# Hybrid decoder layer: FFN gate chunks as 17 rows, FFN inputs made over three periods, weight loads moved and w_down split in three

### What is the reference?

```python
def _modulate(x, shift, scale):
    return _layer_norm(x) * (1 + scale) + shift
def _ffn(h, w_gate, w_up, w_down):
    return (jax.nn.silu(h @ w_gate) * (h @ w_up)) @ w_down
def _post(x, f, gate, g, b):
    return _layer_norm(ALPHA * x + gate * f, g, b)
def _adaln(c, w_ada, b_ada):                       # six parts: shift, scale, gate of mixer and of FFN
    mod = jax.nn.silu(c) @ w_ada + b_ada
    return jnp.split(mod[:, None, :], 6, axis=-1)
# for the prompt (one row of c) and for the samples (one row of c for each 8 rows of x):
mp = _adaln(c_prompt, w_ada[l], b_ada[l])
q, k, v, u, gv = _project(_modulate(yp, mp[0], mp[1]), w_in[l], pos_p, sgu_ln_g[l], sgu_ln_b[l])
mix = jnp.concatenate([_attn_prompt(q, k, v, attn_sinks[l]),       # window 128
                       _sgu_prompt(u, gv, w_s[l], b_s[l])], axis=-1) @ w_o[l]
yp = _post(yp, mix, mp[2], ln1_g[l], ln1_b[l])
yp = _post(yp, _ffn(_modulate(yp, mp[3], mp[4]), w_gate[l], w_up[l], w_down[l]),
           mp[5], ln2_g[l], ln2_b[l])
```

### What was edited?

- The FFN gate's chunks are multiplied with the 17 rows of c as they are (eight matmuls for a chunk instead of 16). VectorE adds the bias into rows 0 to 16 and 32 to 48 of a staging tile, SyncE stores them to HBM, and after the mixer reads them back, the prompt's row spread over 128 partitions and each sample's row to its eight.
- An FFN input's statistics, normalisation and transposes are now in three periods in a row (11, 12, 13 for the first; 13, 14, 15; 15, 16, 17), where the normalisation and transposes were both in the period after the statistics. The normalisation stands later in ScalarE's period, the statistics earlier in VectorE's.
- The weights of gate and up are issued from period 10 instead of 12, and at the end of GpSimd's period instead of its beginning.
- w_down comes in three parts instead of two: eight blocks before the second piece of w_up, six after it, eight at the end.

```diff
-PREP = {13: 0, 15: 1, 16: 2}
-PREP_FOR = {q: p for p, q in PREP.items()}
+STAT_IN = {11: 0, 13: 1, 15: 2}
+NORM_IN = {12: 0, 14: 1, 16: 2}
+TURN_IN = {13: 0, 15: 1, 17: 2}
...
 for _c in range(12):
-    _n += 2 if _c // 2 in (2, 5) else 1
+    _n += 2 if _c // 2 == 2 else 1
     ADA_NO[_c] = _n
...
+    g2d = nc.dram_tensor("g2d", [17, D], F32, kind="Internal").ap()
     x1d = nc.dram_tensor("x1d", [NQ * 128, D], F32, kind="Internal").ap()
...
         wd_sb = W2[:].rearrange("p (f n) -> p f n", f=NF)
-        WD = [(0, 14), (14, NF)]
+        WD = [(0, 8), (8, 14), (14, NF)]
...
         wsTs_sb = WA.take(1024, BF16).rearrange("p (h t) -> p h t", h=8)
-        badaT_sb = WA.take(48)
         posb = WA.take(18)
...
         rt = RH.take(320).rearrange("p (a b) -> p a b", a=4)
+        badaT_sb = RH.take(48)
         assert RH.at <= NF * 384
...
         d_y = [sem("d_y%d" % n) for n in range(2)]
+        d_g2d, d_gate = sem("d_g2d"), sem("d_gate")
         d_wga, d_wua = sem("d_wga"), sem("d_wua")
...
         d_wub = [sem("d_wub%d" % n) for n in range(3)]
-        d_wd = [sem("d_wd%d" % n) for n in range(2)]
+        d_wd = [sem("d_wd%d" % n) for n in range(3)]
...
-            return {4: (5, 4), 5: (2, 3)}.get(c, (7, 5))
+            return {4: (5, 4), 5: (2, 3)}[c]
...
                 e.dma_start(out=res[q % 2], in_=x1d[q * 128:(q + 1) * 128, :]).then_inc(d_res[q % 2], 16)
+            def store_gate(c):
+                cols = slice((c % 2) * 512, (c % 2) * 512 + 512)
+                e.wait_ge(s_ada, ADA_NO[c])
+                r = 32 * (c - 10)
+                e.dma_start(out=g2d[:, cols], in_=mtmp[r:r + 17, :]).then_inc(d_g2d, 16)
+            def spread_gate():
+                e.wait_ge(d_g2d, 32)
+                e.dma_start(out=gate2[:], in_=g2d[0:1, :].broadcast_to([128, D])).then_inc(d_gate, 16)
+                e.wait_ge(s_txr, SMP)
+                for t in range(8):
+                    e.dma_start(out=gate_s[t:128:8, :], in_=g2d[1:17, :]).then_inc(d_gate, 16)
...
             for p in range(1, NPOS + 2):
+                if p in STAT_IN:
+                    load_xa(STAT_IN[p])
                 if NXB <= p + 2 < NPOS:
                     load_x(p + 2)
-                if p + 1 == PREP_FOR[0]:
-                    load_xa(0)
-                if p + 1 == PREP_FOR[2]:
-                    load_xa(2)
                 if p == NPOS:
...
                     store_x1(p - 3)
-                if p == PREP_FOR[0] + 1:
-                    load_xa(1)
+                for c in ADA_IN.get(p, ()):
+                    if c // 2 == 5:
+                        store_gate(c)
                 if p == SMP:
...
             load_res(1)
+            spread_gate()
...
                     load_ada(p + 4)
-                if p == 12:
-                    e.wait_ge(s_tsg, SMP)
-                    load_half(wga, w_gate, 0, d_wga)
-                if p == 13:
-                    load_half(wua, w_up, 0, d_wua)
-                if p == 14:
-                    e.wait_ge(s_adamm, ADA_NO[11])
-                    load_piece(wgb, w_gate, 0, d_wgb)
-                    load_piece(wub, w_up, 0, d_wub)
-                    load_piece(wgb, w_gate, 1, d_wgb)
                 if p == NPOS:
...
                     load_piece(wub, w_up, 1, d_wub)
+                    load_down(*WD[1], d_wd[1])
                 if mixed(a):
...
                     terms_x(p + 2)
-                if p in PREP:
-                    terms_h2(PREP[p])
+                if p in STAT_IN:
+                    terms_h2(STAT_IN[p])
+                if p == 10:
+                    e.wait_ge(s_tsg, SMP)
+                    load_half(wga, w_gate, 0, d_wga)
+                if p == 11:
+                    load_half(wua, w_up, 0, d_wua)
+                if p == 12:
+                    e.wait_ge(s_adamm, ADA_NO[10])
+                    load_piece(wgb, w_gate, 0, d_wgb)
+                    load_piece(wub, w_up, 0, d_wub)
+                if p == 13:
+                    e.wait_ge(s_adamm, ADA_NO[11])
+                    load_piece(wgb, w_gate, 1, d_wgb)
...
             e.wait_ge(s_wo, 2 * NQ)
-            load_down(*WD[1], d_wd[1])
+            load_down(*WD[2], d_wd[2])
...
         def pe_program(e):
-            def ada_gate(c, p):
+            def ada_gate(c):
...
                 for n, grp in enumerate((1, 0)):
-                    if c // 2 == 5:
-                        e.wait_ge(s_ada, ADA_NO[c - 1] - (c % 2 if n == 0 else 0))
-                        if n:
-                            e.wait_ge(s_gl, p)
                     for k in range(8):
...
                     ins.then_inc(s_adamm, 1)
+            def ada_rows(c, b):
+                wa = ring[c % NSLOT].rearrange("p (k n) -> p k n", k=8)
+                e.wait_ge(d_ring[c % NSLOT], 16 * (c // NSLOT + 1))
+                for k in range(8):
+                    ins = e.matmul(out=bank(b)[0:17, :], lhsT=siluT[:, k, :], rhs=wa[:, k, :], start=(k == 0), stop=(k == 7))
+                ins.then_inc(s_adamm, 1)
...
                         e.wait_ge(s_gl, p - 1)
-                        if p - 1 in ADA_IN:
-                            e.wait_ge(s_ada, ADA_NO[ADA_IN[p - 1][-1]])
                 elif p > 1:
...
                     e.wait_ge(d_mask, 32)
-                if p - 1 in PREP:
-                    e.wait_ge(s_h2d, PREP[p - 1] + 1)
+                if p in TURN_IN:
+                    e.wait_ge(s_h2d, TURN_IN[p] + 1)
                 t = tile_of(p)
...
-                    c = ADA_IN[p + 1][-1]
-                    e.wait_ge(s_ada, ADA_NO[c] - (1 if c // 2 in (2, 5) else 0))
+                    e.wait_ge(s_ada, ADA_NO[ADA_IN[p + 1][-1]])
                 if p + 1 in KEYS_IN:
...
                     e.wait_ge(s_ex, 2 * (p - 1))
-                    ada_gate(4, p)
-                    ada_gate(5, p)
+                    ada_gate(4)
+                    ada_gate(5)
                     e.wait_ge(s_ada, ADA_NO[5])
...
                     for c in ADA_IN.get(p, ()):
-                        if c // 2 in (2, 5):
-                            ada_gate(c, p)
+                        if c // 2 == 5:
+                            ada_rows(c, 7)
                         else:
...
                         transpose_cache(KEYS_IN[p])
-                    if p - 1 in PREP:
-                        transpose_h2(PREP[p - 1])
+                    if p in TURN_IN:
+                        transpose_h2(TURN_IN[p])
                 if p - 1 == SMP:
...
                     copy_vector(3)
-                if p - 1 in PREP:
-                    norm_h2(PREP[p - 1])
                 if mixed(p - 2) and early and p - 1 != SMP:
...
                     copy_cache_t(KEYS_IN[p])
+                if p in NORM_IN:
+                    norm_h2(NORM_IN[p])
                 if early:
...
                 before = ADA_NO[c - 1] if c else 0
-                if c // 2 in (2, 5):
+                if c // 2 == 2:
                     cols = slice((c % 2) * 512, (c % 2) * 512 + 512)
-                    gate = gate1 if c // 2 == 2 else gate2
-                    if c // 2 == 2:
-                        e.wait_ge(s_vec, 4)
-                    else:
-                        e.wait_ge(d_bg2, 16)
-                    if c // 2 == 5:
-                        e.wait_ge(s_txr, SMP)
-                    for n, (b, dst) in enumerate(zip(gate_banks(c), (gate_s, gate))):
+                    e.wait_ge(s_vec, 4)
+                    for n, (b, dst) in enumerate(zip(gate_banks(c), (gate_s, gate1))):
...
                             e.wait_ge(s_ada, before + 1)
-                        e.tensor_tensor(out=dst[:, cols], in0=bank(b), in1=gate[:, cols], op=ALU.add).then_inc(s_ada, 1)
+                        e.tensor_tensor(out=dst[:, cols], in0=bank(b), in1=gate1[:, cols], op=ALU.add).then_inc(s_ada, 1)
+                elif c // 2 == 5:
+                    cols = slice((c % 2) * 512, (c % 2) * 512 + 512)
+                    e.wait_ge(d_bg2, 16)
+                    e.wait_ge(s_adamm, before + 1)
+                    r = 32 * (c - 10)
+                    e.tensor_tensor(out=mtmp[r:r + 17, :], in0=bank(7)[0:17, :], in1=gate2[0:17, cols], op=ALU.add).then_inc(s_ada, 1)
                 else:
...
                 e.wait_ge(s_dn, q + 1)
+                if q == 0:
+                    e.wait_ge(d_gate, 9 * 16)
                 own.done(e.tensor_tensor(out=f_, in0=f_, in1=(gate_s if q == SQ else gate2)[:], op=ALU.mult))
...
                 for c in ADA_IN.get(p, ()):
-                    if c // 2 != 5:
-                        ada(c)
+                    ada(c)
                 if early:
                     gate_stats(p)
-                if p - 1 in PREP:
-                    evac_h2(PREP[p - 1])
+                if p in TURN_IN:
+                    evac_h2(TURN_IN[p])
+                if p in STAT_IN:
+                    stats_h2(STAT_IN[p])
                 if p == 1:
...
                     gating_weights(wsTs_sb, 1, d_wsTs, s_wss)
```

(5 more changed lines are left out.)

### What did one profiled run look like?

One profiled execution on the slowest core, in us unless ns is written; L12 is line 12 of the kernel. 1 busy time (PEld: TensorE's weight loads), 2 busy tenths in 40 slices (PEclk: granted clock), 3 DMA queues, 4 the chain that ended last, 5 costly groups with the idle time before them and its releaser, 6 DMA issues.

```text
span 858.7 us, 15464 instructions; the slowest of 8 cores (846.8 to 858.7 us)
## 1 busy us (share of the span) xinstructions
PE 766.8 (89%) x5174; PEld 434.7 (51%) x5227; DVE 428.1 (50%) x910; ACT 336.2 (39%) x582; POOL 257.7 (30%) x351
## 2 busy tenths in 40 slices
PE   0267889988899788998999999999999999999995
PEld 0223445544555454554546654665466546655872
DVE  3321477767767677523364426532753175316416
ACT  2135669888878788422103300340034103310210
POOL 1404267768676667620010001000100010001001
PEclk9997999999999899999999999999999999999998
DMA  9999949991349991999232002300230023001201
GB/s 150 157 175 190 149 81 190 195 187 57 112 114 190 212 183 53 187 220 184 44 137 85 1 1 109 113 2 1 96 126 2 1 78 119 1 1 74 75 2 49
DMA packets 48871, 87.98 MB, mean 102 GB/s; under 512 B 9477, under 2 KB 29925, under 8 KB 48762
## 3 DMA queue, kind: packets, MB, share of 16 engines
q0 software_dynamic: 33888, 37.62, 31.1%
q1 hardware_dynamic: 14906, 49.37, 17.3%
HBM read 106.25 MB, written 20.32 MB: 147 GB/s over the span
## 4 chain that ended last, share of the span: by engine, by line
PE 61%; DMA 12%; issue 8%; DVE 7%; POOL 7%; ACT 4%; DVEq 0%; SPq 0%; POOLq 0%; ACTq 0%
PE ps L983 18%; PE ps L960 17%; PE ps L956 17%; DMA RX<-w_up 4%; DMA W<-w_in 3%; PE ps L758 3%; DMA RX<-xp 2%; PE ps L921 2%; PE ps L728 2%; DMA expsink<-sinks 1%; DMA RX<-xs 1%; POOL rstd L556 1%; POOL RX L594 1%; POOL RH L606 1%; DVE RX L1486 1%
## 5 line engine op out<-in xcount | busy, mean ns | idle before, releaser
L1230 ACT ACTIVATE sg<-ps 128x384 f32<-128x384 f32 (+1 forms) x132 | 62.2, 472 | 332.8 <-PE ps L956 332.8
L1507 DVE TENSOR_TENSOR RH<-sg,ps 128x384 bf16<-128x384 f32 (+1 forms) x132 | 70.0, 531 | 176.3 <-PE ps L960 137.2
L983 PE MATMUL ps<-W,RH 128*128 128x512 bf16 x688 | 151.1, 379 | 0.8
L758 PE MATMUL ps<-W,RH 128*128 128x512 bf16 (+1 forms) x532 | 114.0, 363 | 7.2 <-POOL RH L625 1.5
L983 PEld LDWEIGHTS ps<-W,RH 128*128 128x128 bf16 x704 | 69.0, 98 | 82.2
L554 POOL TENSOR_SCALAR rsP<-mvP 128x1 f32<-128x1 f32 x17 | 13.6, 798 | 292.0 <-DVE mvP L1316 285.7
L956 PE MATMUL ps<-RH,RX 128*128 128x384 bf16 (+1 forms) x528 | 91.9, 317 | 4.1 <-DMA RX<-w_up 3.6
L960 PE MATMUL ps<-RH,RX 128*128 128x384 bf16 (+1 forms) x528 | 93.2, 320 | 0.0
L956 PE MATMUL ps<-RH,WA 128*128 128x384 bf16 (+1 forms) x528 | 91.9, 317 | 0.1
L960 PE MATMUL ps<-RH,WA 128*128 128x384 bf16 (+1 forms) x528 | 91.9, 317 | 0.0
L758 PEld LDWEIGHTS ps<-W,RH 128*128 128x128 bf16 x552 | 53.2, 100 | 58.5 <-issue 15.8
(11 more groups left out here) (176 smaller groups left out, 981.2 us busy)
## 6 DMA issues: line engine op xcount, KB each, us to landing
RX<-w_ada POOLq DMA_DIRECT2D x12, 1024.0 KB, 24.7
RR<-x1d SPq DMA_DIRECT2D x24, 512.0 KB, 4.1
x1d<-RX SPq DMA_DIRECT2D x17, 512.0 KB, 7.4
yp<-RR SPq DMA_DIRECT2D x15, 512.0 KB, 2.7
RX<-xp SPq DMA_DIRECT2D x12, 512.0 KB, 7.2
xa<-x1d SPq DMA_DIRECT2D x10, 512.0 KB, 5.3
W<-w_down POOLq DMA_DIRECT2D x1, 3584.0 KB, 35.1
WA<-w_gate POOLq DMA_DIRECT2D x1, 2816.0 KB, 29.3
```

Source lines behind the costliest of these rows:

```text
L758: ins = e.matmul(out=out[:, 0:w], lhsT=hT[:, k, :], rhs=w_in_sb[:, k, c0:c0 + w], start=(k == 0), stop=(k == 7))
L983: ins = e.matmul(out=bank(b + half), lhsT=hidT[:, f, t * 128:(t + 1) * 128], rhs=wd_sb[:, f, half * 512:(half + 1) * 512], start=(f == 0), ...
L1230: e.activation(out=sg[:, (f % 2) * 384:(f % 2) * 384 + N], in_=bank(2 * (f % 2))[:, 0:N], func=AF.Silu).then_inc(s_si, 1)
L1507: e.tensor_tensor(out=hidT[:, f, 0:N], in0=sg[:, (f % 2) * 384:(f % 2) * 384 + N], in1=bank(2 * (f % 2) + 1)[:, 0:N], op=ALU.mult).then_in ...
```

### How fast was the old version?

| what | us |
|---|---|
| time, median of 3 | 860.42 (860.35 to 862.93) |
| the profiled execution | 860.25 |
| span of its slowest core (core 2) | 858.7 |
| spans of the eight cores | 857.2, 854.9, 858.7, 846.8, 857.3, 848.6, 855.8, 851.4 |
| TensorE busy, core 2 | 766.8 (89% of the span) |
| VectorE, ScalarE, GpSimd busy | 428.1, 336.2, 257.7 |
| TensorE busy in 60 to 400 us | 298.4 of 340 |
| TensorE busy in 400 to 560 us | 159.7 of 160 |

### What did the forecast say?

TensorE was taken to set the time, losing only its waits and a clock dip; 3.6 + 5 + 1 + 2.3 - 1 + 3.6 + 1.5 - 2 = 14 us, counted as 12, gave 848.5 us, range 842 to 856.

### What happened to the run time?

The edit cost 0.85% of the run time.

The changed kernel takes 869.34 us (median of four, 867.38 to 870.21) where the kernel before takes 861.47 us: the ratio is 1.0085, with a 95% interval of 1.007 to 1.0099. It is slower by about 7.3 us by this ratio (the medians are 7.9 us apart). Some executions ran longer, with the cores of one die at a lower granted clock; the ratios leave these out, the medians beside them in the experiments do not. In the profiled executions core 0 is the slowest now (868.7 us; core 2 with 858.7 us before), and the mean of the eight spans went from 853.8 to 862.7 us.

What follows compares the result with a forecast made beforehand.

Steps and rivals of the forecast that it cites:

- all bytes of w_down still stand before w_up's third piece: FFN weights: all the bytes still precede the third pieces, wanted 5 us sooner, so 2 us of new wait.
- The gain from the order of w_down: w_up's second piece: six fourteenths of w_down moves behind it, removing its 3.6 us wait and about 1.5 us of low clock.
- Gate chunks with half the matmuls: FFN gate on TensorE: 17 rows need eight matmuls instead of 16, so two chunks save 2 x 1.8 = 3.6 us.
- Waits on the rotation and the gelu: Mixer periods: FFN inputs over three periods, weight issues last, give back 5 of 6.1 us (rotation 4.4, gelu 1.7).
- The clock dip: Mixer output projection: with a shorter gap before it, full clock instead of 5.29 us, saving 2 to 2.5 us with neighbours.
- The wait of the scores: Mixer, scores waiting 4.6 us for the turned input: about 3.5 stays behind VectorE's eight evacuations, 1 us comes back.
- The norm ahead of the gelu of u: Mixer: the normalisation now standing ahead of the gelu of u gives back (loses) about 1 us.
- Its way to slower: Periods 13 and 15: VectorE falls behind, early weights hold up x loads, late periods stretch, 864 us; slower at 0.04.
- weights from period 10 alone bring nothing: Early issue of gate and up weights: no gain by itself, since no wait on the first halves is seen.

### Why the change made the kernel slower, and where the prediction failed

The prediction said 848.5 us, 12 us faster, with a chance of 0.9; the kernel became 7.3 us slower (ratio 1.0085). It had the direction wrong and no term for the largest cost.

**The main cause is the read-back of the gate.** The change makes the gate as 17 rows, stores them to HBM and reads them back spread over the partitions: 1 MB that the kernel before did not move. It is issued some 24 us after the first gate block of the FFN, when the 16 DMA engines are full (mean busy share 1.04 from 373 to 395 us and 1.11 from 395 to 415 us, on the slowest core) with the last weights, which TensorE is about to need. In the mean of the cores the time from the first gate block to the end rose from 511.0 to 516.9 us. TensorE waited up to 8.4 us for w_up's last piece, plus 2.6 us for its next 16 matmuls at low clock (2.72 + 2.76 us where such groups of eight take 1.46 each).

With the read-back alone moved behind that piece, the piece landed 24.8 us after its issue instead of 31.1 (mean of the cores), the stretch took 511.7 us, and the kernel was as fast as before (ratio 1.0004). With the weights of gate and up issued two periods later the stretch took 515.3 us, 511.8 with the read-back behind w_up's last piece as well, and 510.1 with it behind all of the weights. So the read-back's place costs 5.2 us with the early weights, and 3.5 us (behind w_up) to 5.2 us (behind everything) with the later ones, out of 5.9 us lost in this stretch. Three kernels that have the same transfers there took 515.3 to 516.9 us, which is how far such a mean can be trusted. The read-back took 18.8 us beside the weights and 3.4 us alone (its 512 KB transfer), and was first needed some 60 us after its issue.

The Trainium skill, "DMA: Bandwidth & Descriptors", section "Issuing engines are not separate DMA queues", says that transfers issued by SyncE and by GpSimd run on the same 16 DMA engines and interleave. The trace agrees: read-back and weights are on different queues, and each landed later beside the other (18.8 us against 3.4, 31.1 against 24.8).

**The prediction left this traffic out.** Its step was: all bytes of w_down still stand before w_up's third piece, which is wanted 5 us sooner, so a new wait of 2 us. The mechanism was right, the wait moved from the second piece to the third, but its size was 8.4 us on the slowest core and 5.7 in the mean of the cores. The sum counted the bytes of one queue, the weights', and not those of the other, which the same change had filled.

**The gain from the order of w_down was mis-sized too.** It was booked at 3.6 us of wait and 1.5 us of low clock. With w_down put back into two parts, TensorE waited 3.4 to 9.7 us for the second piece on seven cores and the time from the first gate block to the end was 515.9 us, nearly the changed kernel's 516.9. With all waits for w_up and w_down gone but 0.2 us on one core, it was 510.1, only 0.9 us below the kernel before. Two things made the gain small. The wait was 3.6 us on the slowest core before, but 2.5 us in the mean of the cores, and none on one. And another wait grew, for which the forecast had no term: the transposes of the fourth FFN input, made within the first blocks of the FFN, stood 0.9 us in the mean for their normalisation before, 2.5 us in the changed kernel and 2.6 us in the kernel with 510.1 us. The terms of this normalisation stand in GpSimd's queue behind the issues of the last weights, which wait until the last x1 tile is stored. Of the 1.6 us, 1.2 go away with w_down in two parts; that its extra issue and its bytes delay this store is likely, but was not tested alone.

**The mixer gave nothing where 10.9 us were booked.** From period 12 to the first gate block it took 95.2 us before and 95.8 after.

- Gate chunks with half the matmuls: 3.6 us forecast, 2 x (3.61 - 1.90) = 3.4 us measured. This step held.
- Waits on the rotation and the gelu, 5 us forecast from spreading the FFN inputs and issuing weights last: this is the step of the mixer that failed. The 1.7 us wait on the gelu went, and period 14 did shrink, from 19.3 to 14.8 us. Most of that goes with the three weight issues that no longer stand in this period: with the FFN inputs' old schedule, the early weights and the gate's 17 rows it took 15.8 us. But period 13 grew from 17.6 to 23.9 us and took it all. VectorE stood 5.8 us for the second FFN input and 3.2 us for an x tile, loads that took 17.8 and 20.7 us. With the weights issued two periods later the same loads took 5.5 and 4.7 us and the period 16.7 us, with the same work on VectorE. With the FFN inputs' old schedule and the early weights it took 20.8 us. So the early weights cost 7.2 us in this period; 3.1 us of that come only with the FFN input's load in the same period, queued ahead of the x tile.
- The clock dip, 2.3 us forecast: not removed but moved. Before, the granted clock was 0.77 of 2.4 GHz in the mean from 283 to 298 us on the slowest core, after waits of 1.7 us each; after the change it was again 0.77 in the same stretch, behind waits of 3.9 and 3.7 us. Both dips stand behind waits of TensorE, though not every wait brought one: before, at 319.9 us, matmuls behind a wait of 2.3 us ran at full clock. By the Trainium skill, "TensorE: Matmul & The Clock Gate", section "What's actually happening", the low clock is the state at rest and activity releases it. The two dips agree with that.
- The wait of the scores, 1 us forecast: 1.0 us came back in the mean of the cores (4.25 to 3.25 us), 1.7 us from the slowest core before to the slowest after (4.6 to 2.9). This step held.
- The norm ahead of the gelu of u, 1 us given back by forecast: the wait of the x transposes for that gelu rose from 1.7 to 3.7 us on the slowest core (seven waits each) and from 1.7 to 4.3 us in the mean. With the FFN inputs' old schedule it was 1.7 us again. The mechanism was right and its size too small, by half or more.

**What the forecast had seen.** Its way to slower was VectorE falling behind in periods 13 and 15 with x loads held up by early weights, at 864 us. Period 13 went that way, for the transfers and not for VectorE's own work, and period 15 did not (15.3 us in both kernels). But it had no word on the gate's read-back, which costs more. That weights from period 10 alone bring nothing was right and too kind: issued two periods later, they leave the mixer 3.8 us shorter (92.0 against 95.8 us).

**What remains.** With the weights two periods later and the read-back behind all of them, the change is worth 0.68% (ratio 0.9932), some 5.8 us, half of the 12 forecast: 2.7 us in the mixer and 0.9 us behind it, in the mean of the cores. The profile's span fell by 2.7 us in the mean, as this kernel reached period 12 0.9 us later. Over all fast executions the mean of the cores fell by 3.4 us and the slowest core by 5.2 us, so part of the ratio is that the cores end closer together. What brings them closer was not looked into. That the mixer gave 3 us and not 11 was only partly followed up: with the weights two periods later, 14 to 15 and 15 to 16 took 17.0 and 17.5 us, up from 14.8 and 15.3, so it seems that the weights hold up other loads wherever they run beside them; the loads of those periods were not looked at. A place for the weights that holds up none of them was not tried.

### What carries over to other kernels?

When a change trades matmuls for a trip through HBM, add its bytes to the transfers in flight at that moment, on all queues, and ask which of them is awaited: here 3.4 us less on TensorE were bought with 1 MB that cost 3.5 to 5.2 us, though the data itself was not needed for another 60 us. Order transfers by when their data is first used, with a wait on the landing of what is more urgent. And an earlier prefetch is not free in itself: if nothing waited for it, moving it forward can only meet other loads. Size a gain on the mean of the cores and not on the slowest one alone, and look at what the next wait behind the removed one will be.

### What did the runs show of the hardware that was not expected?

- Three 512 KB transfers on SyncE's queue, issued within 4 us, landed after 10.3, 17.8 and 20.7 us beside a running weight transfer of 2816 KB and two of 1024 KB issued at 265.8 and 266.8 us. They landed after 3.6, 5.5 and 4.7 us where the next weight transfer was issued only after the last of them. Here the slowing fell hardest on the later ones of the queue, not evenly.
- The 1 MB of the read-back moved the landing of w_up's last piece (768 KB) from 24.8 to 31.1 us after its issue with the early weights, and from 25.1 to 30.1 us with the later ones, in the mean of the cores. On the slowest core the low clock behind the wait added 2.6 us over 16 matmuls.
